# Residual half loaded in the last up round, late squares summed by TensorE, four output tiles stored ahead of the state rows

## The diff under test

- In each block's last up round SyncE loads the first half of the residual as soon as both products of the second operand have been read (event E_P5), ahead of all slot loads; before, it was issued between slots E and F. ScalarE waits in the first down round for only one of the stage stores before its first `snap` write, and for the others before the last.
- After the first block six late squares are no longer added by VectorE; TensorE sums them from their own places. The sums and factors of the second half of the columns stand one step earlier in TensorE's order, the update V1 earlier in VectorE's.
- After the second block the reciprocal for the samples stands ahead of the updates X0 and X1.
- The first four row tiles of y are stored ahead of the state rows.

```diff
--- before.py
+++ after.py
@@ -110,8 +110,8 @@
 
 
 TAIL_SQUARES = [(c, k, False) for k in range(KH) for c in range(2)]
-FFN1_SQUARES = TAIL_SQUARES + [(0, 4, False), (0, 6, False), (0, 5, False), (0, 7, False),
-                               (1, 5, False), (1, 4, False), (1, 6, False), (1, 7, False)]
+FFN1_SQUARES = TAIL_SQUARES + [(0, 4, False), (0, 6, False), (0, 5, True), (0, 7, True),
+                               (1, 5, True), (1, 7, True), (1, 4, True), (1, 6, True)]
 FFN2_SQUARES = TAIL_SQUARES + [(1, 5, True), (1, 7, True), (0, 4, False), (0, 6, False), (0, 5, True), (0, 7, True),
                                (1, 4, True), (1, 6, True)]
 
@@ -136,7 +136,7 @@
 
 
 
-LAST_UPDATES = ("W0 W1 F0 F1 V0 X0 X1 Y0 Y1 Z0 Z1 S0 S1 V1".split(),
+LAST_UPDATES = ("W0 W1 F0 F1 V0 X0 X1 Y0 Y1 V1 Z0 Z1 S0 S1".split(),
                 "Y0 Y1 S0 S1 V0 W0 W1 V1 F0 F1 X0 X1 Z0 Z1".split())
 
 FIRST_EVENTS = [{e: n for n, e in enumerate(itertools.chain(*order), 1)}
@@ -792,6 +792,9 @@
 
                 def after(event, rho=-1):
                     sp.wait_ge(ffn_mm, done(f, ROUNDS + rho, event))
+
+                after(E_P5[1])
+                sp.dma_start(x2[:, 0:KH, :], x_dram[:, 0:KH, :]).then_inc(x2_loaded[0], 16)
                 after(E_P6[1])
                 load_slot(f, 0, 0)
                 after(E_P2[1])
@@ -814,7 +817,6 @@
                 next_weights(f, g + 1, 0, 0)
                 next_weights(f, g + 1, 1, 0)
                 store_stage(f, g, 6)
-                sp.dma_start(x2[:, 0:KH, :], x_dram[:, 0:KH, :]).then_inc(x2_loaded[0], 16)
                 after(E_P3[1])
                 load_slot(f, 0, 5)
                 next_weights(f, g + 1, 0, 1)
@@ -1041,6 +1043,16 @@
             sp.dma_start(x_dram[:, 6:8, PH:TOK], x[:, 6:8, PH:TOK]).then_inc(x_spilled_late, 16)
             ffn(1)
 
+            def store_rows(t):
+                if t == NT - 1:
+                    sp.wait_ge(yrow_act, 2)
+                else:
+                    sp.wait_ge(yrow_dve, 2 * t + 2)
+                dst = (outs["y_prompt"].rearrange("b s d -> (b s) d")[t * P:(t + 1) * P, :] if t < NT - 1
+                       else outs["y_sample"].rearrange("b s d -> (b s) d"))
+                sp.dma_start(dst, yrow[:, t, :]).then_inc(y_stored, 16)
+            for t in range(4):
+                store_rows(t)
             sp.wait_ge(tail_ready, 2)
             sp.dma_start(outs["rglru_prompt"].rearrange("o b d -> (o b) d"), tailrow[0:1, :]).then_inc(state_stored, 16)
             sp.dma_start(outs["rglru_sample"].rearrange("o b d -> (o b) d"), tailrow[1:NSEQ, :])\
@@ -1049,14 +1061,8 @@
               .then_inc(state_stored, 16)
             sp.dma_start(outs["conv_sample"].rearrange("o b w d -> (o b w) d"), tailrow[NSEQ + HIST:TAIL, :])\
               .then_inc(state_stored, 16)
-            for n, t in enumerate((0, 1, 2, 3, NT - 1, 4, 5, 6, 7)):
-                if t == NT - 1:
-                    sp.wait_ge(yrow_act, 2)
-                else:
-                    sp.wait_ge(yrow_dve, 2 * t + 2)
-                dst = (outs["y_prompt"].rearrange("b s d -> (b s) d")[t * P:(t + 1) * P, :] if t < NT - 1
-                       else outs["y_sample"].rearrange("b s d -> (b s) d"))
-                sp.dma_start(dst, yrow[:, t, :]).then_inc(y_stored, 16)
+            for t in (NT - 1, 4, 5, 6, 7):
+                store_rows(t)
             sp.wait_ge(state_stored, 16 * 4)
             sp.wait_ge(y_stored, 16 * NT)
 
@@ -1537,11 +1543,10 @@
                         return
                     unit_hi(act, f, g, 12)
                     unit_hi(act, f, g, 13)
+                    count = f * ROUNDS + ROUNDS
                     if rho == 0:
-                        count = f * ROUNDS + ROUNDS
-                        for s in range(3):
-                            act.wait_ge(stage_stored[s], 32 * count * (3 if s == 0 else 2))
-                        act.wait_ge(hs_stored, 32 * count)
+
+                        act.wait_ge(stage_stored[2], 32 * count * 2)
                     snap_down(1, 0, E_P6[0], 12)
                     unit_hi(act, f, g, 14)
                     snap_down(1, 1, E_P6[1], 14)
@@ -1552,6 +1557,10 @@
                         sample_copy()
                     unit_hi(act, f, g + 1, 0)
                     unit_hi(act, f, g + 1, 1)
+                    if rho == 0:
+                        act.wait_ge(stage_stored[0], 32 * count * 3)
+                        act.wait_ge(stage_stored[1], 32 * count * 2)
+                        act.wait_ge(hs_stored, 32 * count)
                     snap_down(2, 0, E_P7[0], 7)
                     unit_hi(act, f, g + 1, 4)
                     snap_down(2, 1, E_P7[1], 8)
@@ -1610,7 +1619,7 @@
                         act.wait_ge(ffn_mm, done(f, ALL - 1, EVENTS))
                     normalised(0, k)
                     if k == 1:
-                        squares(i, 12, 13)
+                        squares(i, 12, 14)
                     elif k == 2:
                         squares_of_samples(i)
                     elif k == 3:
@@ -1619,9 +1628,8 @@
                         root(i, 2)
                         v_split(3, E_P4[1])
                     elif k == 6:
-                        squares(i, 13, 15)
+                        squares(i, 14, 16)
                         factor_copy(1, 2)
-                squares(i, 15, 16)
                 root(i, 1)
 
                 nc.scalar.activation(nstd[:, 13:14], epst[:, 0:1], ACT.Gelu_apprx_tanh)
@@ -2385,13 +2393,13 @@
                         add_squares(1, 9, 10)
                         x_part(0)
                         x_part(1)
-                        add_squares(1, 10, 12)
                         unit_lo(dve, f, g, 14)
                         unit_lo(dve, f, g, 15)
                         y_part(0)
                         y_part(1)
                         reciprocal(1, 0)
                         v_split(0, E_K1[1])
+                        v_part(1)
                         normalised(0, 0)
                         normalised(0, 1)
                         z_part(0)
@@ -2409,10 +2417,7 @@
                         s_part(1)
                         v_split(3, E_P3[1])
                         normalised(0, 7)
-                        v_part(1)
-                        add_squares(1, 12, 15)
                         normalised(0, 8)
-                        add_squares(1, 15, 16)
                         tmp = n_sqs[1][:, :, :]
                         samples_modulated(1, x2[:, :, SEQ:TOK], tmp, tmp, False)
                         reciprocal(1, 1)
@@ -2449,11 +2454,10 @@
                         f_part(0)
                         f_part(1)
                         add_squares(3, 6, 8)
-                        add_squares(3, 10, 11)
+                        reciprocal(3, 2)
                         x_part(0)
                         x_part(1)
-                        add_squares(3, 11, 12)
-                        reciprocal(3, 2)
+                        add_squares(3, 10, 12)
                         tmp = n_sqs[1][:, :, :]
                         samples_modulated(3, x2[:, :, SEQ:TOK], tmp, tmp, False)
                         z_part(0)
@@ -3360,14 +3364,13 @@
                 for t in ((0, 2, 3, 1) if k == 0 else range(4)):
                     if k == 0 and t == 1:
                         pe.wait_ge(x_written, last_update(0, "Z0"))
-                    if k == KT - 1 and t == 2:
+                    if k == 6 and t == 1:
                         spread(1, 1)
                     v_step(0, t, k)
                 if k == 3:
                     sample_sums(1)
                 elif k == 5:
                     spread(1, 2)
-                elif k == 6:
                     half_sums(1, 1)
 
             pe.wait_ge(x_written, last_update(0, "Z1"))
```

## The program it belongs to

```python
x = x + 0.5 * ada[:, 2][:, None] * _swiglu(_modulate(_rms(x, g_ffn1), ...), w_ffn1_gate, w_ffn1_up, w_ffn1_down)
xn = _modulate(_rms(x, g_mix), ada[:, 3], ada[:, 4])
m, new_buf, h_last, v_state = _mixer(xn, ...)      # recurrence, spatial gate, output projection
x = x + ada[:, 5][:, None] * m
x = x + 0.5 * ada[:, 8][:, None] * _swiglu(_modulate(_rms(x, g_ffn2), ...), w_ffn2_gate, w_ffn2_up, w_ffn2_down)
y = _modulate(_rms(x, g_final), ...)               # _rms: x * rsqrt(mean(x * x) + eps) * g
```

## The kernel as it stood

| | before |
|---|---|
| median of 3 runs (lowest to highest) | 2468.84 us (2466.03 to 2469.91) |
| the profiled execution | 2471.01 us, span 2469.3 us |
| TensorE (PE) busy | 2394.9 us, 97% |
| VectorE (DVE) / ScalarE (ACT) busy | 1658.4 us, 67% / 1051.8 us, 43% |
| DMA, mean over the span | 154 GB/s |
| load of a residual half, issue to landing | 12.2 us median of 6 |

### Profiler output for the unedited kernel

One profiled execution on the slowest core, in us unless ns is written; L12 is line 12 of the kernel. 1 busy time (PEld: TensorE's weight loads), 2 busy tenths in 40 slices (PEclk: granted clock), 3 DMA queues, 4 the chain that ended last, 5 costly groups with the idle time before them and its releaser, 6 DMA issues.

```text
span 2469.3 us, 31909 instructions
## 1 busy us (share of the span) xinstructions
PE 2394.9 (97%) x11458; PEld 2023.8 (82%) x11458; DVE 1658.4 (67%) x2665; ACT 1051.8 (43%) x1830; POOL 130.1 (5%) x172
## 2 busy tenths in 40 slices
PE   7999999999899999999999999999999999989997
PEld 3677777777788877999999999987777788878886
DVE  6876667666566785655666666479777667666676
ACT  4544444544333452433344434245445444433334
POOL 0000000000000000000011110000000000000000
PEclk9999999999999999999999999999999999999997
DMA  9355445556866523411222113414445534487632
GB/s 356 116 176 186 158 141 168 188 164 220 304 231 230 179 97 104 132 55 52 64 64 64 55 56 100 159 56 156 158 156 176 177 112 154 171 324 268 230 137 79
DMA packets 247344, 381.03 MB, mean 154 GB/s; under 512 B 16689, under 2 KB 158185, under 8 KB 246070
## 3 DMA queue, kind: packets, MB, share of 16 engines
q1 hardware_dynamic: 234526, 345.15, 40.4%
q0 software_dynamic: 10240, 33.56, 4.9%
q10 hardware_dynamic: 2456, 0.75, 0.1%
HBM read 262.93 MB, written 116.47 MB: 154 GB/s over the span
## 4 chain that ended last, share of the span: by engine, by line
PE 78%; DVE 10%; DMA 5%; issue 3%; ACT 2%; SPq 0%; ACTq 0%; DVEq 0%
PE bank L543 22%; PE bank L544 22%; PE bank L545 22%; DVE u_lo L637 2%; DMA h_dram<-stage_lo 2%; PE bank L2987 2%; PE bank L2989 2%; PE bank L2990 2%; DMA wraw<-in_w_ffn_down 2%; DVE wraw L664 1%; PE bank L2884 1%; PE bank L3005 1%; PE bank L3007 1%; DVE x L2323 1%; PE bank L2903 1%
## 5 line engine op out<-in xcount | busy, mean ns | idle before, releaser
L637 DVE TENSOR_TENSOR u_lo<-wraw,u_hi 128x512 fp32r<-128x512 f32 (+2 forms) x532 | 316.2, 617 | 267.7 <-ACT u_hi L631 264.9
L543 PE MATMUL bank<-ops,u_hi 128*128 128x512 f32 x1232 | 486.8, 395 | 5.4 <-issue 2.4
L544 PE MATMUL bank<-ops,u_hi 128*128 128x512 f32 x1232 | 483.2, 392 | 0.0
L545 PE MATMUL bank<-ops,u_lo 128*128 128x512 f32 x1232 | 482.2, 391 | 0.0
L631 ACT ACTIVATE u_hi<-wraw 128x512 fp32r<-128x512 f32 (+2 forms) x532 | 287.0, 567 | 243.9 <-PE bank L545 148.7
L543 PE MATMUL bank<-xn_hi,w_hi 128*128 128x384 f32 x1104 | 370.1, 335 | 5.3 <-ACT ww L1718 2.0
L544 PE MATMUL bank<-xn_lo,w_hi 128*128 128x384 f32 x1104 | 368.9, 334 | 0.0
L545 PE MATMUL bank<-xn_hi,w_lo 128*128 128x384 f32 x1104 | 368.9, 334 | 0.0
L543 PEld LDWEIGHTS bank<-ops,u_hi 128*128 128x128 f32 x1232 | 232.7, 189 | 69.1 <-issue 8.8
L545 PEld LDWEIGHTS bank<-ops,u_lo 128*128 128x128 f32 x1232 | 232.8, 189 | 50.2
L544 PEld LDWEIGHTS bank<-ops,u_hi 128*128 128x128 f32 x1232 | 233.0, 189 | 48.4
(11 more groups left out here) (325 smaller groups left out, 4211.7 us busy)
## 6 DMA issues: line engine op xcount, KB each, us to landing
h_dram<-stage_hi SPq DMA_DIRECT2D x154, 256.0 KB, 2.4
h_dram<-stage_lo SPq DMA_DIRECT2D x154, 256.0 KB, 2.8
ada_raw<-in_w_ada POOLq DMA_DIRECT2D x96, 256.0 KB, 3.2
raw<-in_w_in SPq DMA_DIRECT2D x48, 512.0 KB, 4.7
wraw<-in_w_ffn_gate SPq DMA_DIRECT2D x44, 512.0 KB, 3.9
wraw<-in_w_ffn_up SPq DMA_DIRECT2D x44, 512.0 KB, 4.9
wraw<-in_w_ffn_down SPq DMA_DIRECT2D x48, 384.0 KB, 5.0
x<-x_dram SPq DMA_DIRECT2D x6, 2304.0 KB, 12.2
```

The costliest lines, as they stand in the source:

```text
L543: nc.tensor.matmul(out, hi, mov_hi, start=first, stop=False, skip_group_check=True)
L544: nc.tensor.matmul(out, hi, mov_lo, start=False, stop=False, skip_group_check=True)
L545: return nc.tensor.matmul(out, lo, mov_hi, start=False, stop=last, skip_group_check=True)
L637: nc.vector.tensor_tensor(unit(u_lo, f, g, u, n), unit_source(u, n), unit(u_hi, f, g, u, n).bitcast(F32), ALU.subtract).then_inc(u_lo_read ...
```

## Forecast, written ahead of the run

TensorE was taken to bound the kernel, with the DMA the limit at the passages from up to down rounds. Gains of 11 + 4.5 + 2 less 1.5 gave 16 us: 2453 us, range 2445 to 2463.

## On the chip

Run time stayed within half a per cent, down by 0.41%.

| | before | changed | ratio, 95% interval |
|---|---|---|---|
| first comparison, 13 runs each, median (lowest to highest) | 2469.91 us (2466.03 to 2474.74) | 2459.89 us (2453.69 to 2464.15) | 0.9959 (0.9950 to 0.9969) |
| the same kernels once more, 11 and 6 runs | 2468.05 us (2466.07 to 2473.61) | 2458.13 us (2454.39 to 2461.76) | 0.9959 (0.9947 to 0.9971) |

The changed kernel is faster by 0.41%, 10 us. Its profiled execution took 2460.7 us, with a span of 2459.0 us.

A forecast was written before the change was run, and what follows sets the result against it.

The forecast's parts named there:

- The sums handed to TensorE: After the first block: six added squares cost TensorE some 6 us, most of a 2.8 us wait goes; 1.5 us lost.
- The residual half loaded early: Both passages from up to down rounds: slots F and H land some 6 us sooner; 5.5 us each, 11 us gained.
- The earlier reciprocal: After the second block: moving the reciprocal earlier removes most of TensorE's 2.7 us wait; 2 us gained.
- The four early stores: Kernel end: last store finds an idle DMA, issue and landing take 4 to 5 us; about 4.5 us gained.
- The other side: Last up round: early load delays slot and stage transfers, TensorE waits, two times 5.7 us; about 2475 us; slower, chance 0.06.

## Review

### Why the prediction was right or wrong

10 us less was measured, where 16 us were forecast. The direction was right, and so were the mechanisms of the three gains: loading half of the residual early, an earlier reciprocal, earlier stores. The main cause of the gain is the early load, 7.4 us at the two passages from up to down rounds; the main cause of the missing 6 us is the cost of the sums, 5 to 7 us instead of 1.5 us. That is the step that failed. The size of the early load's term was 3.6 us too high as well, and a reciprocal worth more than forecast offset most of that: that the total came within 6 us is in part luck.

**The sums handed to TensorE: forecast 1.5 us lost, measured 5 to 7 us lost.** With this part alone put back, the changed kernel took 2454.4 us against 2471.2 us of the kernel before (ratio 0.9932), while the full change reaches 0.9959, and its stretch at the end of the first block took 110.3 us instead of 114.9 and 116.8 us. The prediction had the added work right (six squares of eight instructions, 6 us; they took 6.6 to 7.4 us), booked 4.5 us of waits as saved, and put the clock at nothing. But TensorE's waits there fell only from 4.3 us to 2.6 us. The wait of 2.8 us for VectorE's addition became one of 2.0 us for ScalarE's square: the addition was only the last 0.8 us of a chain that begins with the residual update. Taking the last link out of a chain saves that link, and here it cost 16 instructions, 2.95 us in the timeline, on the engine that bounds the kernel. With the same sums placed far apart the granted clock stays at 1.00 from 890 to 920 us, and the stretch at the end of the first block is still 5.1 us longer than without them (114.8 against 109.7 us), so it is the instructions and not the clock that make up most of the loss. The lower clock of the changed kernel added some 1 us in one profile and 3 us in the other; this is an estimate from the stretches of 114.9 and 116.8 us, after about 1 us of waiting is set apart that only the kernel with the sums far apart has. The timeline of 901 to 912 us shows the fall, in the kernel before and then in the changed one:

```profile
904.02 0.94 PE L2903 MATMUL bank<-ones,acc 128*128 128x1 f32 x8
...
904.83 0.49 PE L543 MATMUL bank<-w_hi,xn_hi 128*128 128x512 f32 x1
...
906.31 0.60 PE L2935 MATMUL bank<-ident,nrst 128*128 128x128 f32 x4
...
906.67 0.47 PE L543 MATMUL bank<-w_hi,xn_hi 128*128 128x512 f32 x1
...
907.44 0.40 PE L543 MATMUL bank<-w_hi,xn_hi 128*128 128x512 f32 x1
```

```profile
901.10 0.95 PE L2907 MATMUL bank<-ones,acc 128*128 128x1 f32 x8
...
901.91 4.41 PE L2907 MATMUL bank<-ones,tsq 128*128 128x1 f32 x32
...
906.17 0.77 PE L543 MATMUL bank<-w_hi,xn_hi 128*128 128x512 f32 x1
...
907.60 1.05 PE L2939 MATMUL bank<-ident,nrst 128*128 128x128 f32 x4
...
908.31 0.78 PE L543 MATMUL bank<-w_hi,xn_hi 128*128 128x512 f32 x1
...
909.73 0.63 PE L543 MATMUL bank<-w_hi,xn_hi 128*128 128x512 f32 x1
...
911.01 0.63 PE L543 MATMUL bank<-w_hi,xn_hi 128*128 128x512 f32 x1
...
911.96 0.39 PE L543 MATMUL bank<-w_hi,xn_hi 128*128 128x512 f32 x1
```

Before, eight sum instructions take 0.94 us and the products go on at once at near full rate. In the changed kernel forty stand in one run; the clock falls to the lower of its two levels, 1.2 GHz, for a part of the stretch (granted clock 0.74 from 900 to 910 us), and the products after it, three instructions each, start 1.28 us apart (909.73 to 911.01 us) instead of 0.7 us. The Trainium skill, page "TensorE: Matmul & The Clock Gate", part 1, "What's actually happening", says that the default state is throttled and that activity releases it; the trace agrees in that the clock is not always at its upper level, and it shows that TensorE was counted busy without a gap (10.00 of 10 us) through the sums before this fall. The same section says that the number of slow matmuls varies between runs of one kernel; the two profiles here vary too (a granted clock of 0.74 and 0.92 against 0.83 and 1.00 in the two stretches from 900 to 920 us).

**The residual half loaded early: forecast 11 us gained, measured 7.4 us.** The mechanism held for slot F. TensorE's wait for slot F (hidden rows that the down rounds read) fell from 8.1 to 2.5 us, and the two passages became 3.6 and 3.8 us shorter by the traces. With this part alone the kernel took 2460.8 us against 2471.2 us, 10 us less with an interval of 6 to 14 us, which by itself would not tell 7.4 us from 11 us. The forecast let slots F and H land some 6 us sooner (5.7 us at 411 GB/s). It left out that the early load stands in the same queue ahead of the small stage stores. They landed in 6.1 us instead of 3.1 us, SyncE came to slot F's issue 1.6 us later, and in the 10 us before the passage the DMA moved only 252 GB/s. Slot H could not be issued sooner at all (644.17 us against 644.04 us), since SyncE waited 3.1 us until the last stage stores had landed. That TensorE would still need H right behind F was foreseen and came: it waited 1.6 us for H at the first passage. The part also moved ScalarE's waits for the stage stores, which the forecast gave no price; they were not run apart from the load.

**The earlier reciprocal: forecast 2 us, measured 4.4 us.** The wait of 2.7 us went entirely. The forecast left out the low clock behind the wait: with the edit alone the clock between 2430 and 2450 us rose from 0.64 and 0.50 to 0.75 and 0.91, and the kernel took 2465.2 us against 2471.2 us (5.2 us less by the ratio, with an interval of 2.5 to 8.2 us). The clock still fell to 0.50 to 0.58 for some 5 us in every kernel without the wait, so only part of the low stretch went.

**The four early stores: forecast 4.5 us, measured 4.8 us.** The end of the span came 4.5 us after VectorE's last row instead of 9.2 us, as forecast. The 4.8 us are the difference between two stretches of the traces, 10.46 to 10.65 us in all five profiles with the stores and 15.3 us in all three without; it was not run alone.

**The other side** (early load holding back the transfers of the last up round) did not win, but shows in a small form in the later stage stores. The prediction named this only as its way to a slower kernel and gave it no share in the forecast. That the later stores account for the near 2 us missing at each passage is read from the trace; it was not tried alone.

### What to carry to other kernels

- Before an addition is moved from an idle engine to the one that bounds the kernel, look at what the wait would end with once the addition is gone. If the next releaser stands just behind, only the difference is saved, and all the moved work is paid.
- Where added instructions stand can cost more than the instructions. Here the same added sums lengthened their stretch by 5 us with the pieces far apart, by 5 to 7 us in one run of forty, and by 13 us in pieces close to another run of sums; a lower clock for what follows was part of it, and in the last case a new wait of 2.3 us for the factors too.
- Stretches of two traces are compared at the same place in the work and not at the same microsecond: a kernel that is 6 us ahead shows another clock in the same ten microseconds.
- A large load moved to where the DMA has room is good, but count the small stores that it will stand ahead of in the same queue, who waits for them, and which later load may not be issued before they have landed.

### What was not expected of the hardware

- Cutting a run of narrow matmuls into pieces made the clock fall earlier and for longer, when the pieces came near another run of sixteen: the granted clock was 0.66 over 10 us, and the stretch took 122.6 us against 116.8 us in one run (2.3 us of it a new wait). With the pieces and the run of sixteen starting 2.3 to 4.6 us apart the clock was 1.00 throughout.
- The same code at the end of the kernel, with the same wait of 2.4 to 2.7 us, ran over the same 20 us of work at a mean clock of 0.57 in the kernel before and of 0.69 in the kernel with only the early load, a difference of 3.3 us over the stretch. Without the wait the clock was between 0.71 and 0.83 in six profiles. A single profile's clock is therefore weak evidence for a part of some 2 us.
